# Two-layer transformer trunk: VectorE's sums, operand waits and the first shared-K/V weights in another order around the MLPs

**Trace summary.** How to read it: one execution, slowest core, us unless ns; L and a number is a source line. 1 busy time by engine, 2 the same in 40 slices (tenths; PEclk the granted TensorE clock), 3 DMA queues, 4 the chain that set the end, 5 groups by cost and what they waited for, 6 DMA issues and landing times.

```text
span 2282.1 us, 36318 instructions
## 1 busy us (share of the span) xinstructions
PE 2197.5 (96%) x11916; PEld 1890.2 (83%) x11916; DVE 1615.3 (71%) x3218; ACT 1161.2 (51%) x2487; POOL 809.0 (35%) x1427
## 2 busy tenths in 40 slices
PE   7999999979999999999999999989999999999998
PEld 6899999968878888778787989987878888778777
DVE  6788888886666666876686488875666666876773
ACT  5566666664455555443353366664555555443342
POOL 2333333323622222332344255542622222332321
PEclk9999999999999999999998999999999999999999
DMA  6111100004234445754352100004334445754352
GB/s 198 41 29 29 28 28 22 1 19 152 88 125 152 152 152 203 267 185 149 106 188 93 38 20 20 20 10 133 98 125 153 152 153 181 268 206 132 108 182 77
DMA packets 187210, 255.95 MB, mean 112 GB/s; under 512 B 15008, under 2 KB 135840, under 8 KB 182432
## 3 DMA queue, kind: packets, MB, share of 16 engines
q1 hardware_dynamic: 187040, 253.82, 33.6%
HBM read 174.09 MB, written 79.69 MB: 111 GB/s over the span
## 4 chain that ended last, share of the span: by engine, by line
PE 76%; DVE 11%; issue 5%; ACT 3%; DMA 2%; DVEq 1%; POOLq 1%; POOL 0%; SPq 0%; ACTq 0%
PE score L2125 41%; PE trb L2125 13%; PE proj L2125 13%; PE pv L2125 6%; DVE xop L1502 2%; DVE w_op L1502 2%; PE trb L2168 1%; DMA w_quad<-in_mlp_w_down 1%; DVE pb L2035 1%; DVE wTb_lo L1502 1%; ACT p L1052 1%; PE trb L2517 1%; DMA xop<-u_dram 1%; PE trb L2222 0%; DVE osum L2057 0%
## 5 line engine op out<-in xcount | busy, mean ns | idle before, releaser
L2125 PE MATMUL score<-xop,w_op 128*128 128x512 f32 x3840 | 895.1, 392 | 13.5 <-DVE xT L1817 9.7
L2125 PEld LDWEIGHTS score<-xop,w_op 128*128 128x128 f32 x3840 | 722.6, 189 | 172.4 <-DVE w_op L1502 12.9
L2125 PE MATMUL trb<-xop,w_op 128*128 128x512 f32 x1536 | 361.6, 390 | 6.1 <-DVE quad L1817 3.4
L847 POOL TENSOR_TENSOR w_quad<-w_quad,w_sum 128x512 f32<-128x512 f32 x64 | 89.1, 1392 | 769.3 <-DVE w_op L1502 769.3
L2125 PEld LDWEIGHTS trb<-xop,w_op 128*128 128x128 f32 x1536 | 287.7, 188 | 68.5 <-DVE w_op L1502 7.6
L974 ACT ACTIVATE w_op<-w_quad 128x512 fp32r<-128x512 f32 (+1 forms) x336 | 215.4, 643 | 244.6 <-PE score L2125 122.3
L1502 DVE TENSOR_TENSOR w_op<-w_quad,w_op 128x512 fp32r<-128x512 f32 (+1 forms) x336 | 294.0, 879 | 39.1 <-ACT w_op L974 39.1
L1817 DVE TENSOR_TENSOR xT<-score,xT 128x512 f32<-128x512 f32 x160 | 109.9, 687 | 148.9 <-PE score L2125 141.8
L1502 DVE TENSOR_TENSOR xop<-xop 128x1024 fp32r<-128x1024 f32 x112 | 146.3, 1324 | 8.3 <-ACT xop L974 8.3
L974 ACT ACTIVATE quad<-score 128x512 f32<-128x512 f32 x96 | 57.3, 596 | 175.8 <-PE score L2125 173.3
L2125 PE MATMUL proj<-wa_hi,a_hi 128*128 128x384 f32 x418 | 142.6, 341 | 0.0
(11 more groups left out here) (312 smaller groups left out, 4551.1 us busy)
## 6 DMA issues: line engine op xcount, KB each, us to landing
xop<-u_dram SPq DMA_DIRECT2D x112, 512.0 KB, 5.1
u_dram<-quad SPq DMA_DIRECT2D x32, 1536.0 KB, 10.3
w_quad<-in_mlp_w_up SPq DMA_DIRECT2D x64, 512.0 KB, 5.7
w_quad<-in_mlp_w_down SPq DMA_DIRECT2D x64, 512.0 KB, 5.0
wa_raw<-in_a_w_qkv SPq DMA_DIRECT2D x96, 128.0 KB, 2.5
quad<-xT_dram SPq DMA_DIRECT2D x32, 256.0 KB, 3.8
xT_dram<-xs SPq DMA_DIRECT2D x32, 256.0 KB, 2.9
u_dram<-quad SPq DMA_DIRECT2D x32, 256.0 KB, 4.2
```

What stands on the lines that cost most here:

```text
L847: return pool.tensor_tensor(out, x, y, ALU.subtract)
L2125: return nc.tensor.matmul(out, a, b, start=start, stop=stop, **kw)
```

**Timings so far.**

| what | value |
|---|---|
| time, median of 3 runs | 2285.87 us (2279.99 to 2289.95) |
| the profiled execution: time, span | 2283.82 us, 2282.1 us |
| busy TensorE, VectorE, ScalarE, GpSimd | 96%, 71%, 51%, 35% of the span |
| chain that ended last: TensorE, VectorE | 76%, 11% |
| granted TensorE clock over the span | 0.987 |
| granted clock, 930 to 940 us (first MLP's turn) | 0.83 |
| granted clock, 1240 to 1250 and 1250 to 1260 us (behind the first MLP) | 0.65 and 0.67 |
| VectorE busy, 910 to 920, 920 to 930, 930 to 940 us | 9.44, 9.62, 8.90 of 10 us |
| TensorE waits, 870 to 1050 us / 1170 to 1290 us | 5.1 us / 6.2 us |

**Reference program.**

```python
h = rms_norm(x, g);  x = x + diff_attention(h, ...)          # layer 0
x = x + sq_relu_mlp(rms_norm(x, g), w_up[0], w_down[0])      # first MLP
kv = rms_norm(x, kv_norm_g) @ w_kv                           # shared K and V
x = x + swa_sink_attention(rms_norm(x, g), ..., k, v)        # layer 1
x = x + sq_relu_mlp(rms_norm(x, g), w_up[1], w_down[1])      # second MLP

def sq_relu_mlp(h, w_up, w_down):
    u = jax.nn.relu(h @ w_up)
    return (u * u) @ w_down
```

**Change tried.**

- At the turns, the refill's splits are spread over other steps, a product of a refilled unit waits for each half of its operand by itself, and the first sum of such a unit (P1) is made one step sooner.
- The last up unit's scaling and differences, its stores, and the x loads behind them come three steps later.
- The first half of w_kv is loaded into a free weight buffer (`wb_first`) two units earlier; its low parts are made in two groups of four at steps 222 and 223 instead of behind the loop.
- The first two projections are interleaved, six chunks of each and then two of each, and the norm sums stand behind both, in another PSUM bank.

```diff
 def refill_at(k):
-    steps = (1, 2, 4, 4, 5, 6, 7, 7, 8, 9, 10, 10, 11, 12)
+    steps = (1, 2, 4, 5, 6, 7, 7, 8, 9, 9, 10, 11, 11, 12)
...
+        def wb_source(k, job):
+            return wb_first[:, k, :] if isinstance(job, int) and job == 0 else wb_raw[:, k, :]
...
# SyncE, segment
+                    if seg == 0 and j == 3 and n == NP - 2:
+                        sp.wait_ge(wop_split, products(0, NP - 2, "S4"))
+                        sp.dma_start(wb_first, wkv[:, :, 0:256]).then_inc(wb_in, 16)
-                    if k == 7 * NU + 7:
+                    if k == 7 * NU + 10:
                         store_first(NU - 1)
-                    if k == 7 * NU + 9:
+                    if k == 7 * NU + 12:
                         store_rest(NU - 1)
...
-                    if k == 7 * NU + 9:
+                    if k == 7 * NU + 12:
                         sp.wait_ge(u_first[1], 16 * (NU // 2) * (seg + 1))
                         sp.wait_ge(u_stored[1], 16 * (NU // 2) * (seg + 1))
                         load_xT(4)
                         load_xT(5)
...
                 if seg == 0:
-                    load_wb(0)
...
# VectorE, segment
-                            later = 5 if n == NU - 1 else 0
+                            later = 8 if n == NU - 1 else 0
...
-                            for which, when in (("P1", 1), ("P6", 3), ...
+                            for which, when in (("P1", 1 if n % 4 else 0), ("P6", 3), ...
...
                     if seg == 0:
+                        if k == 222:
+                            wb_split(0, 3, 0, 4)
                         if k in (218, 220, 222):
                             for t in (0, 3, 2, 1):
                                 last_lo(NP - 4 + (k - 218) // 2, t)
+                        if k == 223:
+                            wb_split(0, 3, 4)
+                            last_lo(NP - 1, 0)
                 if seg == 0:
-                    wb_split(0, 3)
-                    for t in range(4):
+                    for t in (2, 1, 3):
                         last_lo(NP - 1, t)
...
# TensorE, segment
-                    if n >= NU and n % 4 == 0:
-                        pe.wait_ge(op_split, refill_splits(seg, (n - NU) // 4, 2 * slot + 1))
                     for kp in range(4):
+                        if n >= NU and n % 4 == 0 and kp % 2 == 0:
+                            pe.wait_ge(op_split, refill_splits(seg, (n - NU) // 4, 2 * slot + kp // 2))
...
# TensorE, behind the first MLP
-            project(0, 0)
+            def first_projections():
+                for s, chunks in ((0, range(KC - 2)), (1, range(KC - 2)), (0, range(KC - 2, KC)), (1, range(KC - 2, KC))):
+                    tok = slice(P * s, P * (s + 1))
+                    for k in chunks:
+                        if s == 0:
+                            pe.wait_ge(wb_lo_done, k + 1)
+                            pe.wait_ge(b_split, 2 * k + 2 if k < KC - 2 else 14)
+                        last = three(proj_bank(s)[:, 0:256], (b_hi[:, k, tok], b_lo[:, k, tok]),
+                                     (wb_rows(0, k, 0), wb_rows(1, k, 0)), k == 0, k == KC - 1)
+                    if KC - 1 in chunks:
+                        last.then_inc(pb_ready, 1)
+            first_projections()
             pe.wait_ge(ss_added, 36)
             for b in range(NB):
-                last = mm(proj[:, b:b + 1], ss[:, P * b:P * (b + 1)], ones[:, 0:1], True, True)
+                last = mm(trb[0][:, b:b + 1], ss[:, P * b:P * (b + 1)], ones[:, 0:1], True, True)
```

More of the change, by code:

```diff
@@ L302, in trunk @@
         ss = sb("ss", [P, S], F32)
+        wb_first = w_quad[0][:, :, :, :].rearrange("p a k n -> p (a k) n")
         w_raw = [w_quad[1][:, i, :, :].rearrange("p k (a n) -> p (k a) n", n=P) for i in range(2)]
@@ L460, in y_count @@
         def y_count(seg, n, which):
-            return 7 * NU * seg + 7 * (n - NU) + ("P1", "P6", "P2", "P7", "P5", "P4", "P3").index(which) + 1
+            count = 7 * NU * seg + 7 * (n - NU) + ("P1", "P6", "P2", "P7", "P5", "P4", "P3").index(which) + 1
+            if n % 4 == 0 and n > NU and which == "P1":
+                return count - 1
+            return count + 1 if n in LAST_OF_SLICE[1:] and which == "P3" else count
         TILE = {(0, 0): 0, (0, 1): 4, (1, 0): 3, (1, 1): 6}
@@ L770, in _ @@
             segment(0)
-            load_wb(1)
+            sp.wait_ge(wb_in, 16)
+            sp.wait_ge(wop_split, OPS)
+            sp.dma_start(wb_raw[:, :, :], wkv[:, :, 256:512]).then_inc(wb_in, 16)
             with sp.Fori(0, KVH) as g:
@@ L923, in _ @@
             pool.wait_ge(ss_sum, 2)
+            pool.wait_ge(wb_lo_done, KC)
             neg_distance(dist_b[:, :], pb[0][:, 0, :], 256, P,
@@ L1202, in wb_split @@
                         act.wait_ge(pb_ready, job * NB)
-                    copy(wb_rows(0, k, job), wb_raw[:, k, :], gains[:, gain, k:k + 1]).then_inc(wb_hi_done, 1)
+                    copy(wb_rows(0, k, job), wb_source(k, job), gains[:, gain, k:k + 1]).then_inc(wb_hi_done, 1)
             def segment(seg):
@@ L1811, in wb_split @@
                     dve.wait_ge(wb_hi_done, job * KC + k + 1)
-                    low(wb_rows(1, k, job), wb_raw[:, k, :], wb_rows(0, k, job), gains[:, gain, k:k + 1])\
+                    low(wb_rows(1, k, job), wb_source(k, job), wb_rows(0, k, job), gains[:, gain, k:k + 1])\
                         .then_inc(wb_lo_done, 1)
@@ L1932, in segment @@
                 for k in range(OPS + 6):
-                    for n in sorted(range((k - 16) // 7, k // 7 + 1), key=lambda n: (n < NU, n)):
+                    for n in sorted(range((k - 19) // 7, k // 7 + 1), key=lambda n: (n < NU, n)):
                         at = k - 7 * n
@@ L1944, in segment @@
                         elif NU <= n < NP:
-                            for which, when in (("P1", 1), ("P6", 3), ("P2", 4), ("P7", 5), ("P5", 6), ("P4", 7), ("P3", 8)):
+                            for which, when in (("P1", 1 if n % 4 else 0), ("P6", 3), ("P2", 4), ("P7", 5), ("P5", 6), ("P4", 7), ("P3", 8)):
                                 if at == when:
@@ L1969, in _ @@
             dve.wait_ge(ss_sum, 2)
-            nc.vector.tensor_copy(msq[:, :], proj[:, 0:NB]).then_inc(sums_read, 1)
+            nc.vector.tensor_copy(msq[:, :], trb[0][:, 0:NB]).then_inc(sums_read, 1)
             def norms(t, s):
@@ L2458, in project @@
                     pe.wait_ge(pb_free, n - 1)
+                if isinstance(job, int) and job == 0 and s == 4:
+                    pe.wait_ge(b_split, 16)
                 for k in range(KC):
@@ L2461, in project @@
                         pe.wait_ge(wb_lo_done, job * KC + k + 1)
[L2462 to L2465, removed]
                     tok = slice(P * s, P * (s + 1))
@@ L2480, in _ @@
             for job in range(2):
-                for s in range(0 if job else 1, NB):
+                for s in range(0 if job else 2, NB):
                     project(job, s)
```

**Forecast.** In both MLPs TensorE was taken as nearly always busy, with VectorE what it waits for. Gains of 6.5 + 2 x (3 + 1.2 - 1.2) = 12.5 us off 2285.87 gave 2273.5 us, range 2264 to 2284.

**Outcome.** Change in run time: +0.58%.

The changed kernel takes 2298.5 us (median of 10 runs, 2295.34 to 2303.74) against 2286.27 us for the kernel before: ratio 1.0058, 95% interval 1.0045 to 1.0071. It is slower by about 0.6%. The profiled executions show the same: spans of 2292.9 and 2282.1 us.

What follows compares the result with a forecast made beforehand.

Steps and rivals of the forecast that it cites:

- lose about 1 us each at most: Second to fourth turn from up to down in each MLP: a loss of about 1 us each at most.
- 6.5 + 2 x (3 + 1.2 - 1.2) = 12.5 us: Whole kernel: 6.5 us at the first MLP's end, then per MLP 3 from the turn, 1.2 gained, 1.2 charged.
- The gain of 1.2 us in the sum: Per MLP, not named in the prediction, which has half-waits return some 0.5 to 1.5 us per MLP.
- the work ahead of the second wait is the same in number, only reordered: Turn from up to down: VectorE has equally many operations ahead of TensorE's second wait, 2.23 us before the change.
- The later stores and x loads: Last store of u and x loads start 8.2 us later; third down unit's adds wait: 1.2 us charged per MLP.
- strongest way to a slower kernel: X loads have no slack, each MLP loses 8.2 us, the turn returns nothing: 2295.8 us; chance of slower 0.07.
- The first turn: Turn from up to down, TensorE waiting 1.73 and 2.23 us: 3 us back of 5.8 per MLP.
- The end of the first MLP: Last product to third projection: early weight splits let TensorE go on at once; 12 us for 18.8, gain 6.5.
- the forecast's own terms: End of the first MLP: 2.9 us push-back, 5.8 for two projections, about 3 for norm sums and their copy.

**Why the prediction was wrong.**

**The main cause: the new list of refill steps.** The prediction said that the second to fourth turn of each MLP "lose about 1 us each at most", and its sum, 6.5 + 2 x (3 + 1.2 - 1.2) = 12.5 us, had no term for that loss. (The gain of 1.2 us in the sum is not named there; it fits the 0.5 to 1.5 us that waits by halves were to give back per MLP.) This is the step that failed: the six stretches around these turns, some 40 us each, went from 231.5 to 240.5 us in all, 1.5 us a turn, and these 9.0 us are most of the 10.8 us by which the span grew. With the old list alone put back they took 230.7 us, and the kernel took 1.0026 of the time of the kernel before in place of 1.0058.

A count of the work could not show this loss. The only argument that the prediction has on the list is one on the first turn, "the work ahead of the second wait is the same in number, only reordered"; for the later turns it gives none. Such a count holds there: ten refill tiles are split ahead of the add with either list. But the new list makes tiles four to six, one of which VectorE could split ahead of the stretch in which TensorE waits for it, one step later (at the start of that stretch it now idled 0.68 us for TensorE, before it did not), and the eighth tile goes behind ScalarE's wait for a weight load. A product of the refilled unit waits for that add, and in the second turn that wait went from 0.96 to 2.29 us, in the third, with the load as early in both kernels, from 0.63 to 2.21. Undoing either half by itself left the later turns at 239.7 us (eighth tile back ahead of the load; VectorE then had five tiles in the stretch) and 238.1 us (tiles four to six back; VectorE then idled 1.84 us for the load in the second turn). The place of a piece of work matters against the idle time of its engine and against the waits in the same queue; how many pieces stand ahead does not tell it.

**GpSimd slows one tile of that stretch, in both kernels.** A split takes 1.22 us alone; the one at 1011.33 us in the changed kernel took 2.35 us beside a GpSimd operation from 1011.30 to 1012.60. The Trainium skill, "SBUF — State Buffer", section "SBUF: two separate sides", says that VectorE operations with two SBUF inputs and GpSimd operations that read SBUF take the shared port in turn, each for a whole instruction. The trace agrees: the split ends 1.08 us after the GpSimd operation does. The prediction had no price for a tile, alone or beside GpSimd. But this is no cause of the loss: in the kernel before, the split at the same place (1008.79 us) took 2.18 us beside GpSimd.

**The later stores and x loads, the second cause.** The prediction foresaw this mechanism and sized it too small: it charged 1.2 us per MLP. TensorE waited 1.7 and 1.5 us for the third down unit's first add, which waited for the load behind the store, and the stretch around it grew by 2.0 and 1.7 us. With the earlier stores back, the wait was gone (38.1 us in both MLPs). Beside the old list that took the kernel from 1.0026 of the time before to 0.9978; beside the new one from 1.0058 to 1.0042, which is within the noise. With late stores and the old list, or with late stores and tiles four to six back, the stretch in the first MLP grew by 3.8 and 4.2 us, since TensorE ran slower behind the wait (granted clock 0.83 from 970 to 980 us in both). The move bought nothing that can be seen. The prediction's strongest way to a slower kernel, 2295.8 us, came within 3 us of the measured time by luck: it charged the x loads with 16.4 us, and they cost 3.7 in the trace.

**The first turn.** I expected 3 us back per MLP, and none came. The waits in the first MLP went from 3.96 us (1.73 and 2.23) to 4.98 (0.95, 0.51, 3.52): the first shrank, because one tile fewer stood ahead of the sum that it waits for, and the second took it all back, because the tile had only moved behind. Up to the x loads the stretch grew by 2.4 us (65.6 against 63.2) and in the second MLP by 1.2. With the new list kept and the stores put back the two waits were 0.64 and 3.27 us, 3.91 in all, and the stretch took 63.2 us as before. It varied by 2 to 3 us among kernels with the same list, so how much of the growth is the change's is not settled.

**The end of the first MLP.** Here the forecast held: 6.5 us were expected, counted up to the start of the third projection, and up to there the trace shows 6.6. The push-back of the last product was put at 2.9 us and its wait measured 2.65. That the number came out so well is partly luck: the forecast's own terms (2.9, 5.8 and about 3 in place of 18.8) give 7.1; behind the wait the product took 4.36 us in place of 3.02, and the norm sums and their copy 2.5 in place of about 3. What the forecast left out is the third projection itself, which took 4.60 us in place of 2.88, at a granted clock of 0.66 from 1258 to 1263 us. So 4.9 us are left by the trace, and with this part alone on the kernel before 3.9 us were measured (2279.8 against 2283.7 us).

By the traces the sum is: first turns up to the x loads +3.6, x loads +3.7, later turns +9.0, end of the first MLP -4.9, differences elsewhere -0.6, together +10.8 us. That so little is left over is luck as well: a stretch of the attention that these parts do not touch took between 652.7 and 658.6 us in the traces of the variants.

**What to carry to other kernels.**

When operations of an in-order engine are spread over a schedule, ask of each whether it now runs in a stretch where the engine idled or in one where another engine waits for it, and what it stands behind in its own queue; an equal count ahead of a deadline says nothing. Where two limits meet in one stretch, an experiment that lifts one of them shows little, and only both together show what the two cost. A store whose landing frees the place of a load can come to stand on the path with its whole length: count store, load and the add behind it against the next use before moving it.

**What was not expected of the hardware.**

A wait of about 2 us costs itself, and sometimes nearly itself again through TensorE's clock, but not always. Windows of the changed kernel (us, busy time of PE, PEld, DVE, ACT, POOL with counts, granted clock, DMA share, GB/s) behind the waits of 2.29 us at 1018.96 and of 2.2 us at 1099.18:

```profile
1020.00:1030.00 10.00, 10.00 (x39) 8.05 (x39) 8.60 (x12) 1.90 (x3) 2.32 (x2) 0.84 0.34 105
...
1100.00:1110.00 10.00, 9.90 (x44) 7.89 (x43) 9.54 (x13) 1.90 (x3) 2.10 (x2) 1.00 0.33 105
```

Behind the first, the 36 matmuls took 10.01 us at a granted clock of 0.84, a mean of the two levels of 1.2 and 2.4 GHz; behind the second they took 8.7 us with the clock at its upper level throughout. With tiles four to six put back, 60 matmuls behind a wait of 2.3 us took 15.50 us, against 13.60 elsewhere. What decides between the two cannot be read from these runs.
